# An encoder trunk on eight cores: the first stage's loads, Gelus and squares put in another order, with constant matmuls between

## The diff under test

The loads of v's first weights and of x's parts 1 to 3 no longer wait for another load. The load of v's second weights waits for part 1 instead of part 2. ScalarE takes the norm factors of parts 2 and 3 ahead of the first Gelu, the squares of v's tiles come in calls of their own and later, and it changes tables fewer times. TensorE runs 128-column matmuls on the matrix of ones (`warm`), whose result nothing reads, before and between the first sums and v's first tiles; `v_two(0, 1)` comes ahead of `sums(4)`, and sums 5 and 6 come later. VectorE's program isn't changed. The second `norm_table` in the diff is the same definition once more.

```diff
     r8('v', 4, 0)
-    r8('v', 5, 0)
+
+    G.add([3], 'v', 5, 0)
     r8('v', 6, 0)
     r8('v', 7, 0)
-    r8('n', 4)
+    next(ring)
     r8('v', 0, 1)
     r8('v', 1, 1)
+    r8('n', 4)
...
         sp.e.dma_start(out=COLS[:], in_=d_cols[:, :, :]).then_inc(c_cols, 16)
-
-        sp.wait_ge(w_v[0], 16)
         for q in (1, 2, 3):
...
-        pool.wait_ge(x_in[0][0], 16)
         for i in range(4):
             pool.e.dma_start(out=WV[:, 0, 2 * i:2 * i + 2, :], in_=d_wv[:, 0, 2 * i:2 * i + 2, :]).then_inc(w_v[i], 16)
 
-        pool.wait_ge(x_in[2][1], 16)
+        pool.wait_ge(x_in[1][1], 16)
...
-            if nb == 1:
-                act.wait_ge(v_gelu, N.nth['v', t, 1])
-                act.wait_ge(v_sum, t)
-                act.e.activation(out=JUNK[:], in_=VB[:, t, :], func=AF.Square, scale=1.0 / 32,
-                                 accum_out=ST[:, t:t + 1]).then_inc(v_sum, 1)
+
+        def v_squares(t):
+            act.wait_ge(v_gelu, N.nth['v', t, 1])
+            act.wait_ge(v_sum, t)
+            act.e.activation(out=JUNK[:], in_=VB[:, t, :], func=AF.Square, scale=1.0 / 32,
+                             accum_out=ST[:, t:t + 1]).then_inc(v_sum, 1)
...
         squares(3)
+        norm_x(2)
+        norm_x(3)
         v_part(0, 0)
         v_part(1, 0)
-        norm_table(RD[1][:, 0, :])
-        norm_x(2)
-        norm_x(3)
         v_part(2, 0)
         v_part(3, 0)
-        squares(4)
         v_part(4, 0)
         v_part(5, 0)
-        norm_table(RD[0][:, 1, :])
-        norm_x(4)
         v_part(6, 0)
         v_part(7, 0)
-        squares(5)
+        squares(4)
+        norm_table(RD[1][:, 0, :])
+        norm_x(4)
         v_part(0, 1)
         v_part(1, 1)
-        norm_table(RD[1][:, 1, :])
+        v_part(2, 1)
+        squares(5)
+        v_part(3, 1)
+        v_squares(0)
+        v_squares(1)
+        norm_table(RD[0][:, 1, :])
         norm_x(5)
-        v_part(2, 1)
-        v_part(3, 1)
+        v_part(4, 1)
+        v_part(5, 1)
+        v_part(6, 1)
+        v_part(7, 1)
         squares(6)
-        for t in range(4, 8):
-            v_part(t, 1)
         v_part(8, 0)
         v_part(9, 0)
-        norm_x(6)
+        v_squares(2)
+        v_squares(3)
         v_part(8, 1)
         v_part(9, 1)
+        v_squares(4)
+        v_squares(5)
+        norm_table(RD[1][:, 1, :])
+        norm_x(6)
         for t in range(10, 18):
             v_part(t, 0)
             v_part(t, 1)
+            for k in ((t - 4,) if t < 14 else (2 * t - 18, 2 * t - 17)):
+                v_squares(k)
             if t == 14:
                 norm_x(7)
...
+        def warm(n):
+
+            for _ in range(n):
+                pe.e.matmul(PS[:, N.bank['n', 3], 0:128], ONES[:], ONES[:], start=True, stop=True)
+
...
+        pe.wait_ge(ones_set, 1)
+        warm(32)
         sums(0)
+        warm(16)
         v_two(0, 0)
+        warm(8)
         sums(1)
+        warm(20)
         v_two(2, 0)
         sums(2)
         sums(3)
         v_two(4, 0)
         v_two(6, 0)
+        v_two(0, 1)
         sums(4)
-        v_two(0, 1)
         v_two(2, 1)
+        v_two(4, 1)
         sums(5)
-        v_two(4, 1)
         v_two(6, 1)
         v_two(8, 0)
         v_two(8, 1)
-        sums(6)
         for t in range(10, 18):
             v_part(t, 0)
             v_part(t, 1)
+            if t == 10:
+                sums(6)
             if t == 14:
                 sums(7)
```

More of the change, by code:

```diff
@@ L92, in numbers @@
     r8('v', 4, 0)
-    r8('v', 5, 0)
+    G.add([3], 'v', 5, 0)
     r8('v', 6, 0)
     r8('v', 7, 0)
-    r8('n', 4)
+    next(ring)
     r8('v', 0, 1)
     r8('v', 1, 1)
+    r8('n', 4)
     r8('v', 2, 1)
     r8('v', 3, 1)
-    r8('n', 5)
     r8('v', 4, 1)
     r8('v', 5, 1)
+    r8('n', 5)
     r8('v', 6, 1)
@@ L109, in numbers @@
     r8('v', 9, 1)
-    r8('n', 6)
     for t in range(10, 18):
@@ L113, in numbers @@
         r8('v', t, 1)
+        if t == 10:
+            r8('n', 6)
         if t == 14:
@@ L777, in v_part, with norm_table @@
                              func=AF.Gelu_apprx_tanh).then_inc(v_gelu, 1)
-            if nb == 1:
-                act.wait_ge(v_gelu, N.nth['v', t, 1])
-                act.wait_ge(v_sum, t)
-                act.e.activation(out=JUNK[:], in_=VB[:, t, :], func=AF.Square, scale=1.0 / 32,
-                                 accum_out=ST[:, t:t + 1]).then_inc(v_sum, 1)
+        def v_squares(t):
[3 more added lines that the diff above has]
+                             accum_out=ST[:, t:t + 1]).then_inc(v_sum, 1)
         act.wait_ge(eps_set, 1)
         act.e.activation(out=RD[0][:, 0, :], in_=EPSC[:], func=AF.Ln).then_inc(ln_first, 1)
+        def norm_table(unused):
+            act.e.activation(out=unused, in_=EPSC[:], func=AF.Ln).then_inc(ln_first, 1)
         def norm_table(unused):
```

## The program it belongs to

```python
h = rms_norm(x, norm_0)
z = h @ w_in_0                                   # a_u, a_v, a_gate, b_x, b_gate
v = rms_norm(gelu(a_v), g_v)                     # per token, over 1024 features
mixed = einsum('hij,bcjhd->bcihd', w_s, v) + b   # in chunks of 128 tokens
ya = gelu(a_u) * mixed * silu(a_gate)
yb = pooled(b_x) * silu(b_gate)
x = x + concat(ya, yb) @ w_out_0                 # then layer 1: windowed attention
```

## Baseline

| | |
|---|---|
| time, median of 3 runs | 762.21 us (761.33 to 762.57) |
| profiled execution, its own time | 763.96 us |
| its span, slowest core (core 7) | 762.3 us; the cores lie between 754.6 and 762.3 |
| TensorE matmul busy | 730.1 us (96%) |
| ScalarE, VectorE, GpSimd busy | 368.9, 451.3, 342.1 us |
| TensorE busy in 0:10, 10:20, 20:30, 30:40, 40:50 us | 2.34, 6.36, 7.56, 8.94, 8.73 us |
| TensorE busy in 50:60 and each ten after it to 110 | 10.00 us |
| granted clock in 10:20, 20:30, 30:40 us | 0.99, 0.50, 1.00 |

### Profiler output for the unedited kernel

How to read it: one execution, slowest core, us unless ns; L and a number is a source line. 1 busy time by engine, 2 the same in 40 slices (tenths; PEclk the granted TensorE clock), 3 DMA queues, 4 the chain that set the end, 5 groups by cost and what they waited for, 6 DMA issues and landing times.

```text
span 762.3 us, 15002 instructions; the slowest of 8 cores (754.6 to 762.3 us)
## 1 busy us (share of the span) xinstructions
PE 730.1 (96%) x5300; PEld 414.6 (54%) x5300; DVE 451.3 (59%) x711; ACT 368.9 (48%) x539; POOL 342.1 (45%) x306
## 2 busy tenths in 40 slices
PE   4799999999999999999999999999999999999984
PEld 1344455555565554555744444665666766756554
DVE  2546345555555998996232343435556786786767
ACT  1689953333343443343222121325567677677652
POOL 1104444443325555776332332439446646536431
PEclk9799999999999999999999999999999999999998
DMA  8860654220003941005433522689601423432514
GB/s 175 209 251 1 106 95 78 32 50 4 1 2 55 168 78 29 14 1 166 84 102 119 221 111 110 107 274 175 165 19 41 138 80 88 140 85 70 181 31 166
DMA packets 51224, 76.68 MB, mean 101 GB/s; under 512 B 18128, under 2 KB 38224, under 8 KB 48464
## 3 DMA queue, kind: packets, MB, share of 16 engines
q1 hardware_dynamic: 44528, 52.82, 21.7%
q0 software_dynamic: 6624, 22.91, 18.6%
HBM read 77.92 MB, written 16.78 MB: 124 GB/s over the span
## 4 chain that ended last, share of the span: by engine, by line
PE 84%; DMA 5%; DVE 4%; issue 2%; POOL 2%; ACT 2%; SPq 0%; DVEq 0%; POOLq 0%; ACTq 0%
PE ps L1451 34%; PE ps L1521 8%; PE ps L1518 8%; PE ps L1552 6%; PE ps L1560 6%; PE ps L1570 5%; PE ps L1409 4%; DMA XP<-xt 3%; PE ps L1419 3%; PE ps L1625 3%; PE ps L1611 3%; DMA WV<-w_v 2%; PE ps L1532 2%; PE ps L1476 1%; ACT PR L931 1%
## 5 line engine op out<-in xcount | busy, mean ns | idle before, releaser
L1451 PE MATMUL ps<-HT,UGA 128*128 128x512 bf16 (+1 forms) x640 | 130.6, 358 | 0.0
L931 ACT ACTIVATE PR<-ps 128x2048 bf16<-128x2048 f32 x48 | 89.9, 1873 | 22.3 <-PE ps L1611 22.1
L615 POOL TENSOR_TENSOR YB<-YB,SGF 128x512 bf16<-128x512 bf16 (+1 forms) x40 | 71.5, 1810 | 43.9 <-DVE YB L1176 30.0
L1451 PEld LDWEIGHTS ps<-HT,UGA 128*128 128x128 bf16 x640 | 61.0, 98 | 54.4
L594 POOL TENSOR_TENSOR M<-M,UC 128x512 f32<-128x512 f32 (+1 forms) x40 | 53.8, 1346 | 80.6 <-DVE M L1133 79.0
L691 POOL TENSOR_TENSOR Y<-ON,SG 128x512 bf16<-128x512 f32 x31 | 42.1, 1359 | 82.7 <-DVE ON L1241 82.7
L1196 DVE TENSOR_TENSOR XO<-ps,XO 128x512 f32<-128x512 f32 (+1 forms) x40 | 25.1, 637 | 77.4 <-PE ps L1521 74.7
L905 ACT ACTIVATE SQF<-XO 128x512 f32<-128x512 f32 (+1 forms) x40 | 23.5, 587 | 96.4 <-DVE XO L1196 93.6
L1521 PE MATMUL ps<-YB,WO 128*128 128x512 bf16 (+1 forms) x320 | 68.8, 358 | 0.0
L1518 PE MATMUL ps<-YA,WO 128*128 128x512 bf16 (+1 forms) x320 | 68.8, 358 | 0.0
L1451 PE MATMUL ps<-HT,WX 128*128 128x512 bf16 (+1 forms) x320 | 63.5, 358 | 0.0
(11 more groups left out here) (133 smaller groups left out, 1211.3 us busy)
## 6 DMA issues: line engine op xcount, KB each, us to landing
XR<-x_kept SPq DMA_DIRECT2D x8, 1024.0 KB, 7.3
out<-XR SPq DMA_DIRECT2D x7, 1024.0 KB, 4.8
x_kept<-XO SPq DMA_DIRECT2D x3, 2048.0 KB, 7.1
XO<-xt SPq DMA_DIRECT2D x5, 1024.0 KB, 5.9
XP<-xt SPq DMA_DIRECT2D x8, 512.0 KB, 9.7
XP<-xt SPq DMA_DIRECT2D x4, 1024.0 KB, 7.7
UGA<-w_uga POOLq DMA_DIRECT2D x8, 512.0 KB, 6.1
WO<-w_o POOLq DMA_DIRECT2D x8, 512.0 KB, 21.4
```

The source lines that it names most:

```text
L615: pool.e.tensor_tensor(out=y, in0=y, in1=SGF[n % 3][:, 0:w], op=ALU.mult).then_inc(yb_done, 1)
L931: act.e.activation(out=PR[i % 2][:, j, :, :].rearrange("p h q -> p (h q)"), in_=PS[:, 0:4, :].rearrange("p b n -> p (b n)"), func=AF.Exp, ...
L1451: m = pe.e.matmul(p[:, 0:size], w(kc), HT[:, kc, n0:n0 + size], start=kc == 0, stop=kc == 7)
```

## On the chip

Change in run time: +0.39%.

The changed kernel takes 764.68 us (median), the kernel before 762.60 us on the same chips: ratio 1.0039, 95% interval 1.0026 to 1.0052. It is slower, by about 3 us by the ratio: little, but the whole interval lies above 1. Single executions in which the cores of a die ran at a lower granted clock throughout (792.18 us of the changed kernel, 898.77 us of the one before) are left out of the ratios.

The account below looks back on a forecast made before the run. TensorE was taken to bound the kernel almost throughout, mostly waiting or at half clock in the first 34 us. Dense run earlier -6.5, stall +4, half clock +0.5: -2, so 760.2 us, range 756.5 to 764.0.

Parts of the forecast that it names:

- an earlier start of the dense run by 6.5 us: Early v tiles: TensorE's unbroken run of matmuls starts about 6.5 us earlier, at 27 instead of 33.61 us.
- The 4 us from the loads: Tiles 2 and 3: with both transfer waits removed, matmuls start about 4 us earlier, not 9, since weights and x share DMA.
- The 2.5 us from the clock: Tiles 2 and 3: warming matmuls give their 16 matmuls the full rate, another 2.5 us.
- half clock after the wait: After TensorE's stall at tile 14: perhaps 0.5 us lost to matmuls at half clock.
- the wait itself: Ahead of tile 14: TensorE stalls 4 us, reaching it after 46 us while x's last part is ready after 50.
- 43 us were forecast: ScalarE from the dense run's start: Gelus, squares, table loads, norms, x squares and about 3 of waiting take 43 us.
- handing on: Between ScalarE's 43 us of work and the scaling of x's last part: handing on takes 1.6 us.
- the scaling: VectorE scales x's last part only after tile norms 0 to 7; this takes 5.4 us, making 50 in all.
- TensorE's way to tile 14: From the dense run's start: 24 groups of 1.74 us plus 4.6 of sums, 46 us.
- the rest carries through: Later stages keep TensorE full, so what remains of the early gain, -2 us in sum, reaches the kernel's end.
- The rival that was named: Strongest way to slower: dense run only 3 us earlier, stall 6, half clock 2; 764 likelier, 767 worst; slower 0.22.

## Looking back

### Why the prediction was wrong

The prediction was 760.2 us, 2 us faster, in a range of 756.5 to 764.0; the kernel took 764.7 and is slower, by a ratio of 1.0039 (1.0026 to 1.0052).

**The main cause.** The change moves the squares of v's tiles later on ScalarE, and leaves VectorE's order as it was: factors of tiles 0 to 7, and then the norming of x's last part, which tiles 14 to 17 need. Tile 7's squares now come behind tile 11's Gelus, so the norming of the last part starts 7 us after its own factor is ready (69.93 against 76.84 us). TensorE waits 3.97 us for it, on all eight cores, and then runs most of tile 14 at the lower clock. With only VectorE's two steps exchanged, the wait is gone and the kernel takes 758.2 us, 0.9965 of the kernel before (0.9951 to 0.9978): the changed kernel without this one order would have been a gain.

**The step that failed: an earlier start of the dense run by 6.5 us.** The prediction took 4 us of it from loads asked for sooner and 2.5 from a full clock at tiles 2 and 3. On the slowest cores the run starts at 32.16 against 33.61 us, 1.45 us earlier; over all cores the range moves from 30.5-33.6 to 30.5-32.2, and the mean by 0.7 us.

- *The 4 us from the loads: none.* The 8.85 us that ScalarE waited for x's second part was read as time that an earlier request would win. But the DMA engines were already full in that stretch before the change, at a share of 1.01 from 8 to 20 us; that this is the reason is read from the share and wasn't tried by itself. With all loads asked for at once, x's first part is complete at about 13 us instead of 7.6, v's first matmuls start at 16.8 instead of 11.3, and the second part's squares at 18.8 instead of 19.0. With VectorE's two steps exchanged and the load waits put back as before the kernel took 757.8 us, against 758.2 with the steps exchanged alone, so the earlier loads win nothing. The Trainium skill's page "DMA: Bandwidth & Descriptors", section "Queues, rings and completion order", says that each DMA engine goes round the queues that have work for it, packet by packet. The trace is in line with this: the squares of the first part's last quarter started 5.7 us later (13.34 against 7.61 us) once v's weights, on another queue, and x's next parts were asked for at the same time; which of the two delayed it wasn't separated.
- *The 2.5 us from the clock: right in size on the slowest core, its source not shown.* Tiles 2 and 3 took 3.6 us instead of 6.3 (before, 3.6 to 6.4 over the cores). With the constant matmuls left out they took 3.6 us on all eight cores too, and with these kept, the load waits put back and VectorE's two steps exchanged 3.6 to 3.9 us. So neither was needed beside the other, and which part of the change did it stays open. It served to make up for a later start of these tiles: 25.1 instead of 24.5 us.

**The term that was too small: half clock after the wait.** The prediction allowed 0.5 us. Tile 14's 16 matmuls took 5.0 to 6.5 us on the eight cores instead of 3.5, 1.5 to 3 us more, and the granted clock was 0.66 from 80 to 90 us on the slowest core, a mean of its two levels (1.2 and 2.4 GHz). The Trainium skill's page "TensorE: Matmul & The Clock Gate", section "What's actually happening", calls the throttled state the default, which activity lifts. The trace agrees: the clock was 1.00 from 70 to 80 us and fell after TensorE had stood 3.97 us; whether it falls differs between cores and runs, as the last section shows.

**The step that held: the wait itself.** The prediction worked out from ScalarE's order that TensorE would stand 4 us ahead of tile 14; it stood 3.97. This wasn't luck, as the terms held too. From the start of the dense run (32.16 us) to the end of tile 7's squares, 43 us were forecast and 43.1 measured (to 75.28); for handing on 1.6 and 1.6 (to 76.84); for the scaling 5.4 and 5.4; and for TensorE's way to tile 14 46 and 46.2 (to 78.39). All are counted from the dense run's start, so its error didn't touch the wait. (The 0.54 us a Gelu is a little under the 0.55 that 19.8 us for 36 gives, 0.2 us in all.)

**The sum.** On the slowest cores tile 11 starts at 67.87 us, where tile 10 started at 67.59 before and tile 11 3.5 us later: a gain of 3.2 us (1.45 from the start of the dense run, the rest from waits for the sums of x's part 4 that are gone). Of that the wait takes 4.0 and the clock 3.0, so the next stage starts at 99.19 instead of 95.42 us, 3.8 later. From there the forecast that the rest carries through held: to its end each core took 664.4 to 664.9 us, before, after and with VectorE's steps exchanged, but for core 7 before (666.9). So the kernels differ in the first 100 us alone. The mean core starts the next stage at 92.8 us before, at 97.3 after, and at 90.9 with the steps exchanged. The loss of a mean core is thus 4.5 us. The time grew by less (2 us by the medians, 3 by the ratio, 1.5 between these two traces), since it is that of the slowest core: before, that core was 2.7 us behind the mean at the next stage and lost another 2 us later, and after, it was 1.9 behind and lost nothing more.

**The rival that was named** (a dense run only 3 us earlier, a wait of 6, half clock for 2 us, 764) is what happened in kind and in time, but with other sizes: 1.45, 4.0 and 3.0 us.

**What was only half answered.** With each tile's squares put back behind its Gelus the wait ahead of tile 14 fell to 0.6 us or less, and a new one of 2.4 us came ahead of the sums of x's part 5; the kernel took 0.9999 of the kernel before. So the late squares alone aren't a fault: in that order they free ScalarE earlier on. It wasn't the whole order of before, in which ScalarE squared x's part 5 ahead of these tiles' second Gelus. What each part of ScalarE's new order is worth wasn't separated.

### What to carry to other kernels

When work on one engine is moved later, follow its results through the other engines' programs: an engine that works in order holds back all that stands behind the late result, also what needs nothing of it. A wait for a transfer is no measure of what an earlier request wins; first see whether the DMA engines were already full in that stretch, and whose transfer will come later. And add the clock to the price of a new wait on TensorE.

### What the runs showed of the hardware

The same wait doesn't always cost the clock. With the constant matmuls left out all cores waited 3.97 to 4.00 us ahead of tile 14; tile 14's matmuls took 3.61 us on two of them (as fast as without a wait) and 5.3 to 6.1 us on the other six. A shorter wait can cost it: with each tile's squares put back behind its Gelus all cores waited 2.03 and then 0.35 us ahead of the sums of x's part 5; on four of them the granted clock then fell (0.57 from 53 to 57 us on core 3), and on the other four the next 48 matmuls kept the full rate (10.52 us).

The granted clock of a stretch can hide a low rate near the start. In the kernel before, core 7 shows 0.99 for 10 to 20 us, but eight matmuls of 512 columns at 13.63 us took 3.22 us, 0.40 each, as much as in the stretch whose clock is given as 0.50, the lower level of 1.2 GHz (6.34 us for 16). Whether the record of the clock is off there or something else slowed them isn't shown.
